# Recurrent heads of a hybrid decoder step: where the scores, the memory tiles and the sample scores stand in each engine's order

**Profiler page.** One profiled execution on the slowest core, in us unless ns is written; L12 is line 12 of the kernel. 1 busy time (PEld: TensorE's weight loads), 2 busy tenths in 40 slices (PEclk: granted clock), 3 DMA queues, 4 the chain that ended last, 5 costly groups with the idle time before them and its releaser, 6 DMA issues.

```text
span 1420.4 us, 20112 instructions
## 1 busy us (share of the span) xinstructions
PE 1181.1 (83%) x7943; PEld 1028.1 (72%) x7943; DVE 585.8 (41%) x1105; ACT 488.6 (34%) x883; POOL 397.5 (28%) x200
## 2 busy tenths in 40 slices
PE   5668868558885688857978899996999999999998
PEld 3668768558774455534667798672699999998997
DVE  0345456887576533345441313545133333430000
ACT  4332223333244244440001444332145555543122
POOL 2212201212220233331112231552044444444442
PEclk9888677789896678875579999997799999999999
DMA  3222111123130122224416111475033333323232
GB/s 117 65 52 70 46 45 30 38 60 98 31 104 0 45 81 87 90 77 150 134 30 237 45 60 45 142 268 193 6 89 96 96 89 89 89 85 97 74 96 86
DMA packets 165331, 121.82 MB, mean 86 GB/s; under 512 B 7383, under 2 KB 154421, under 8 KB 164974
## 3 DMA queue, kind: packets, MB, share of 16 engines
q1 hardware_dynamic: 149536, 96.35, 22.5%
q10 hardware_dynamic: 12848, 14.08, 3.0%
q0 software_dynamic: 2880, 10.49, 2.7%
HBM read 111.81 MB, written 9.27 MB: 85 GB/s over the span
## 4 chain that ended last, share of the span: by engine, by line
PE 67%; DVE 15%; ACT 6%; issue 6%; DMA 2%; POOL 1%; ACTq 1%; DVEq 0%; POOLq 0%; SPq 0%
PE PS L237 41%; PE PS L912 4%; PE PS L1853 3%; PE PS L387 2%; PE PS L1342 1%; PE PS L1112 1%; DMA raw<-in_w_out 1%; PE PS L2306 1%; ACT ikc L470 1%; PE PS L249 1%; PE PS L1813 1%; PE PS L1799 1%; PE PS L1194 1%; DVE rw L314 1%; DVE tk L581 1%
## 5 line engine op out<-in xcount | busy, mean ns | idle before, releaser
L237 PE MATMUL PS<-ahi,whi 128*128 128x260 f32 (+1 forms) x1456 | 312.3, 297 | 39.7 <-DVE alo L274 18.6
L1600 POOL TENSOR_TENSOR wlo<-raw,whi 128x1024 fp32r<-128x1024 f32 x84 | 201.0, 2393 | 424.3 <-ACT whi L831 424.3
L237 PE MATMUL PS<-alo,whi 128*128 128x260 f32 (+1 forms) x1456 | 302.7, 291 | 0.0
L237 PE MATMUL PS<-ahi,wlo 128*128 128x260 f32 (+1 forms) x1456 | 302.1, 290 | 0.0
L237 PEld LDWEIGHTS PS<-ahi,whi 128*128 128x128 f32 (+1 forms) x1456 | 235.6, 198 | 44.7 <-issue 18.1
L237 PEld LDWEIGHTS PS<-alo,whi 128*128 128x128 f32 (+1 forms) x1456 | 234.7, 197 | 0.0
L237 PEld LDWEIGHTS PS<-ahi,wlo 128*128 128x128 f32 (+1 forms) x1456 | 233.5, 196 | 0.0
L831 ACT CAST whi<-raw 128x1024 fp32r<-128x1024 f32 x108 | 113.2, 1049 | 317.5 <-PE PS L237 295.6
L2690 POOL TENSOR_TENSOR wlo<-raw,whi 128x1024 fp32r<-128x1024 f32 (+1 forms) x31 | 73.1, 2360 | 312.9 <-ACT whi L2728 312.9
L2433 DVE SCALAR_TENSOR_TENSOR PS<-ub,cw,PS 128x512 f32<-128x512 f32 x44 | 33.2, 755 | 157.3 <-ACT PS L2411 157.3
L845 POOL TENSOR_TENSOR wlo<-raw,whi 128x1024 fp32r<-128x1024 f32 x18 | 42.7, 2377 | 106.4 <-ACT whi L831 106.4
(11 more groups left out here) (488 smaller groups left out, 1910.4 us busy)
## 6 DMA issues: line engine op xcount, KB each, us to landing
raw<-in_w_up SPq DMA_DIRECT2D x44, 512.0 KB, 3.8
raw<-in_w_in SPq DMA_DIRECT2D x30, 512.0 KB, 3.8
ckv<-in_cache_mem_v SPq DMA_DIRECT2D x8, 1024.0 KB, 6.0
raw<-in_w_down SPq DMA_DIRECT2D x16, 448.0 KB, 3.8
raw<-in_w_ck SPq DMA_DIRECT2D x8, 512.0 KB, 4.2
raw<-in_w_cv SPq DMA_DIRECT2D x8, 512.0 KB, 4.1
raw<-in_w_out SPq DMA_DIRECT2D x8, 512.0 KB, 4.3
ckv<-in_cache_mem_k ACTq DMA_DIRECT2D x4, 1024.0 KB, 11.1
```

The costliest lines, as they stand in the source:

```text
L237: ins = nc.tensor.matmul(out[0:m, half, 0:HALF], w[:, s, k, 0:m], x[:, k0 + k, half * HALF:(half + 1) * HALF], start=(first and k == 0 and ...
L1600: nc.gpsimd.tensor_tensor(wlo[:, s], raw[:, s], whi[:, s].bitcast(F32), ALU.subtract).then_inc(split_full[s], 1)
```

**Timings so far.**

- median of 3 runs: 1425.79 us (1424.74 to 1425.98)
- the profiled execution: 1422.15 us
- span in its trace, first to last instruction: 1420.4 us
- mean granted TensorE clock over the span: 0.871 of full
- first score product of heads 0 to 3 starts at: 480.69, 518.78, 556.05 and 593.42 us
- first low part of y behind the heads starts at: 631.97 us

**Reference program.**

```
s   = einsum('bhtd,bhsd->bhts', q, k) * exp(logd - m_t)
num = einsum('bhts,bhse->bhte', s, v)
den = sum(s, -1)
h   = num / maximum(abs(den), exp(-m_t))
C   = einsum('bhs,bhse,bhsd->bhed', w_s, v, k)      # state after the prompt
n   = einsum('bhs,bhsd->bhd', w_s, k)
y   = sigmoid(o) * rms_norm(h, gain)
```

**Patch.** The same work is put in another order, and three things are moved within a head:

- TensorE issues scores 0 and 1 before the first numerator, and score `st` from then on two steps ahead of its use. Memory tile 4h stands behind score 2, tile 4h + 1 behind the query of sample 2h, tile 4h + 2 behind the row products of the next head, and tile 4h + 3 behind the sum of the squares. The transposes of tile t - 1 now stand directly ahead of tile t (`pe_mem_step`).
- ScalarE's memory work of a step (`act_mem_step`: `kvT` of tile t - 1, the cast of tile t + 1, then the copy out of tile t - 2) stands in four places of a head: behind decay 1, behind decay 3, behind `nst`, and behind `hrs`.
- The query of sample 2h goes in front of memory tile 4h + 1 on TensorE and behind the fourth `dd` on VectorE; that of sample 2h + 1 in front of the row products on TensorE and ahead of y on VectorE. The banks of the two queries alternate between 2 and 3.

No instruction is added or removed on any engine. The order of GpSimd and of SP is what it was.

```diff
 def pe_satt_k(pe, b):
-    nc.tensor.matmul(pe_bank(pe, 2)[:], rowsel[:, b, :], sw[:], ...).then_inc(bank_full[2], 1)
+    nc.tensor.matmul(pe_bank(pe, 2 + b % 2)[:], rowsel[:, b, :], sw[:], ...).then_inc(bank_full[2 + b % 2], 1)
...
+def pe_mem_step(pe, t):
+    if t:
+        pe_mem_back(pe, t - 1)
+    pe_mem_tile(pe, t)
+def act_mem_step(act, t):
+    if t >= 1:
+        act_mem_tile(act, t - 1)
+    if t >= 2:
+        act_mem_out(act, t - 2)
...
 def pe_ml(pe, h):
-    for st in range(NTT + 1):
-        if st < NTT:
-            ... score st, pe_mem_tile(pe, NTT * h + st)
-        if st >= 1:
-            ... numerator and normaliser of st - 1
-        if st < NTT and NTT * h + st >= 1:
-            pe_mem_back(pe, NTT * h + st - 1)
+    pe_ml_score(pe, h, 0)
+    pe_ml_score(pe, h, 1)
+    pe_ml_nd(pe, h, 0)
+    pe_ml_score(pe, h, 2)
+    pe_mem_step(pe, NTT * h)
+    pe_ml_nd(pe, h, 1)
+    pe_ml_score(pe, h, 3)
+    pe_ml_nd(pe, h, 2)
+    pe_satt_k(pe, 2 * h)
+    pe_mem_step(pe, NTT * h + 1)
+    pe_ml_nd(pe, h, 3)
     ... C and n
+    pe_satt_k(pe, 2 * h + 1)
     if h < H - 1:
         pe_ml_rows(pe, h + 1)
+    pe_mem_step(pe, NTT * h + 2)
     pe.wait_ge(hsq_ready, h + 1)
     nc.tensor.matmul(pe_bank(pe, 0)[:], ones[:], hsq[:], ...).then_inc(bank_full[0], 1)
+    pe_mem_step(pe, NTT * h + 3)
...
 def vec_ml(dve, h):
     ...
+    vec_satt_k(dve, 2 * h)
     dve.wait_ge(sig_exp, h + 1)
     ...
     if h < H - 1:
         vec_ml_m(dve, h + 1)
+    vec_satt_k(dve, 2 * h + 1)
     dve.wait_ge(hrs_ready, h + 1)
```

More of the change, by code:

```diff
@@ L1057, in pe_satt_k @@
         def pe_satt_k(pe, b):
-            nc.tensor.matmul(pe_bank(pe, 2)[:], rowsel[:, b, :], sw[:], start=True, stop=True).then_inc(bank_full[2], 1)
+            nc.tensor.matmul(pe_bank(pe, 2 + b % 2)[:], rowsel[:, b, :], sw[:], start=True, stop=True).then_inc(
+                bank_full[2 + b % 2], 1)
         def vec_satt_k(dve, b):
@@ L1064, in vec_satt_k @@
             dve.wait_ge(skv_full[b % 2], 32 * (b // 2 + 1))
-            V(v.tensor_tensor(kprod[:], skv[:, b % 2], rd_bank(dve, 2).unsqueeze(1).to_broadcast([P, 2, MIX]), ALU.mult),
-              bank_read[2])
+            V(v.tensor_tensor(kprod[:], skv[:, b % 2], rd_bank(dve, 2 + b % 2).unsqueeze(1).to_broadcast([P, 2, MIX]), ALU.mult),
+              bank_read[2 + b % 2])
             dve.sem_inc(k_used, 2)
@@ L1185, in pe_ml_rows, with pe_ml_score, pe_ml_nd @@
                                  stop=True).then_inc(bank_full[i], 1)
+        def pe_mem_step(pe, t):
[7 more added lines that the diff above has]
+                act_mem_out(act, t - 2)
+        def pe_ml_score(pe, h, st):
+            n = SEQ - st * P
+            nc.tensor.matmul(pe_bank(pe, 2 + st % 2)[:, 0:n], z_m[:, H + h, st * P:(st + 1) * P],
+                             z_m[:, h, st * P:SEQ], start=True, stop=True).then_inc(bank_full[2 + st % 2], 1)
+        def pe_ml_nd(pe, h, s):
+            nd = PJ[0]
+            n = SEQ - s * P
+            if s == 0 and h >= 1:
+                pe.wait_ge(h_ready, h)
+            pe.wait_ge(wd_ready, NTT * h + s + 1)
+            nc.tensor.matmul(nd[:, 0, s * P:SEQ], mv_tok[:, s, h * DH:(h + 1) * DH], dd[:, s % 2, 0:n],
+                             start=(s == 0), stop=(s == NTT - 1))
+            nc.tensor.matmul(nd[:, 1, s * P:SEQ], ones[:], dd[:, s % 2, 0:n],
+                             start=(s == 0), stop=(s == NTT - 1)).then_inc(nd_done, 1)
         def pe_ml(pe, h):
@@ L1189, in pe_ml @@
                 pe_ml_rows(pe, 0)
-            nd = PJ[0]
-            for st in range(NTT + 1):
-                if st < NTT:
[L1193 to L1196, removed]
-                if st >= 1:
[L1198 to L1206, removed]
-                if st < NTT and NTT * h + st >= 1:
-                    pe_mem_back(pe, NTT * h + st - 1)
+            pe_ml_score(pe, h, 0)
[9 more added lines that the diff above has]
+            pe_ml_nd(pe, h, 3)
             pe.wait_ge(wv_ready, h + 1)
@@ L1243, in act_ml @@
                 if j >= 2:
-                    act_mem_out(act, j - 2)
                     act.wait_ge(nd_done, j - 1)
@@ L1250, in act_ml @@
                 act.sem_inc(dd_ready, 1)
-                if j >= 1:
-                    act_mem_tile(act, j - 1)
+                if st % 2:
+                    act_mem_step(act, NTT * h + st // 2)
             if h >= 1:
@@ L1263, in act_ml @@
             S(a.copy(nst[:, h], rd_bank(act, 1)[0:1, 0:DH]), bank_read[1])
+            act_mem_step(act, NTT * h + 2)
             act.wait_ge(dn_ready, h + 1)
@@ L1274, in act_ml @@
             S(a.activation(hrs[:], hrs[:], ACT.Exp, scale=-0.5), hrs_ready)
+            act_mem_step(act, NTT * h + 3)
         def vec_ml_m(dve, h):
@@ L1446, in pe_mixers @@
                 pe_ml(pe, h)
-                for b in range(2 * h, 2 * h + 2):
-                    pe_satt_k(pe, b)
             pe_mem_back(pe, 15)
@@ L1502, in vec_mixers @@
                 vec_ml(dve, h)
-                for b in range(2 * h, 2 * h + 2):
-                    vec_satt_k(dve, b)
             for h in range(H):
```

**Forecast.** Heads were bound by TensorE, then by a 14.5 us one-at-a-time chain that also costs the clock. At 29.8 + 2.2 = 32.0 us per head, 20.5 is saved: 1422.15 to 1401.6, plus 3.64 for the median, 1405; range 1397 to 1416.

**After the run.** Change in run time: -1.5%.

The changed kernel takes 1403.33 us in the median of 4 runs (1401.31 to 1406.90); the kernel before, run beside it, 1425.26 (1424.61 to 1425.98). The ratio is 0.985, interval 0.982 to 0.987. The forecast was 1405, with a range of 1397 to 1416. The profiled execution took 1401.46 us, span 1399.7, mean granted clock 0.882 (before 0.871).

What follows compares the result with a forecast made beforehand.

Steps and rivals of the forecast that it cites:

- The squares' slack: Beside tile 4h + 2: squares ready at 21.4 us, 1.1 before TensorE ends the tile and comes to their sum.
- The pause: Behind the sum of squares: TensorE has only transposes for 3.4 us, until ScalarE's copy out frees tile 4h + 3's area.
- The clock: Per head: one fall to half clock, in the stretch ahead of tile 4h + 3, costing 2.2 of 2.85 us.
- rival 2: Two clock falls per head, one in C, n, query and rows, one behind the sum of squares: 1417 us; chance 13%.
- The price: Cost of one clock fall: 2.2 us taken of 2.85, from 5.70 us of products at half speed.
- The sum: Heads 0 to 3 at 33.3, 32.0, 32.0 and 33.5 us, gaining 4.8, 5.3, 5.4 and 5.0: together 20.5.
- Behind the heads: After 631.97 us: nothing is moved, so the rest was let follow as it is.
- Gathers and sample scores: On VectorE: sample scores of 2h end ahead of dn; gathers cost nothing, even 2 us of waiting at worst.
- the core of the gain: Beside tile 4h + 2: logarithm, exponential, hb and squares run while TensorE does the tile, ready 1.1 us before it.

Runs made afterwards that it cites:

- the first attempt: Changed kernel with the query of sample 2h + 1 moved from before the row products into the middle of tile 4h + 2: 1407.51 us.
- the triple sum: Changed kernel with VectorE's sum over the head width of sample 2h done three times, in front of dn: 1404.89 us, ratio 0.986.

**Why the prediction was right, and where not.**

**The head, step by step.** Counted from the first score of head 1 (515.28 us):

| | forecast | measured |
|---|---|---|
| tile 4h ends | 7.4 | 7.4 |
| tile 4h + 1 ends | 14.3 | 14.05 |
| C and n end | 16.6 | 16.4 |
| rows end | 19.2 | 19.2 |
| ScalarE starts the logarithm | 18.6 | 18.3 |
| squares ready | 21.4 | 21.1 |
| tile 4h + 2 ends | 22.5 | 23.9 |
| tile 4h + 3 ends | 29.8, 32.0 with the clock | 31.0 |

The order of work was right everywhere, to within 0.3 us up to the rows. Chain and tile do lie side by side. The squares' slack is 2.8, not 1.1, mostly because the tile ended 1.4 later.

**The pause.** Right: 3.16 us against 3.4, ended by the copy out, with the transposes' wait for `kvT` in front. The experiment that moves copies and transposes removes it and gains as much.

**The clock: the step that failed.** The forecast took one fall per head and put it in the pause. The count was right in heads 0 and 1. The place was wrong: in heads 0 to 2 the clock falls behind n, query and rows, and only head 2 has a second fall, 1.3 us behind the end of its pause. It is the first half of rival 2 that happened, with its second half in head 2 alone. Rows 7, from which the place was taken, hold row products, idle time and a sum in one stretch and couldn't tell them apart. The pause isn't harmless for that: in the first attempt above the clock fell at it in all four heads. Why the same pause passes at full clock in three heads of the changed kernel stays open. The price was mis-sized too: 2.2 was taken, from a slow stretch of 5.70 us; the falls in the tile last 3.4 us, the tile ended 1.4 later than forecast, and the head without the fall was 0.9 shorter. The Trainium skill, "TensorE: Matmul & The Clock Gate" (Why this matters for your kernels), warns of idle gaps between bursts of products. The longest idle piece of the pause is 1.84 us here, and such pauses both passed at full clock and were followed by half clock, so the warning alone doesn't decide.

**The sum.** Head 0 took 32.1 against 33.3, heads 1 and 2 31.0 and 32.3 against 32.0 each, head 3 31.35 against 33.5. Head 3 shows the failed step best: without rows it has no fall, and 33.5 - 2.2 = 31.3 is close to the 31.35 that it took, though in part by luck (tile 15 ends at 29.1, not 28.7, and what follows takes 2.2, not 2.6). All in all the heads shrank by 24.6, where 20.5 were forecast, and the late start and the part behind the heads took 3.9 back. The total agrees better than its terms: the profiled execution took 1401.46, forecast 1401.6. That these two lie 0.1 apart is luck: a gain of 4.1 too much in the heads met a loss of 3.9 outside them.

**Behind the heads.** Forecast was that the rest follows as it is. It has one small new cost. VectorE's and GpSimd's timelines of the changed kernel at that place:

```profile
609.89 4.26 DVE L1464 TENSOR_TENSOR alo<-z_m,ahi 128x512 fp32r<-128x512 f32 x4 [5.62 <-ACT ahi L1455]
```

```profile
609.07 2.35 POOL L845 TENSOR_TENSOR wlo<-raw,whi 128x1024 fp32r<-128x1024 f32 x1 [2.49 <-ACT whi L831]
```

Four low parts took 4.26 us, where they took 2.87 before, at 631.97: the last split now runs until 611.42 beside the first of them. That is the 1.4 by which the part behind the heads is longer.

**Gathers and sample scores.** Right: no wait, and 2.5 us of slack shown by the triple sum. What the forecast's working had wrong is the share of the parts: it called chain beside tile "the core of the gain", and tiles and scores without the sample scores gave nothing. Nor did it put a price on the early scores.

**What to carry to other kernels.**

Work laid beside a chain brought nothing here until every engine of the chain was free in the order it is written in; ask of each in-order engine what stands ahead of the next link, since half of a reordering can be worth nothing. When a pause is left, name the instruction that ends it and look whether it was ready long before: two copies moved on ScalarE and two transposes on TensorE brought another 16 us here. Products of few rows or columns can be spread among full ones: that was worth 0.9 us in head 1 of one profiled execution here, and nothing that the medians show.

**What the runs showed of the hardware.**

- TensorE's clock fell while the engine was busy without a gap: in the 4.9 us before the fall it was busy for 4.90, the last 3.7 of them with n (one column), the query (8 of 128 rows) and the rows (4 of 128). Behind the heads it stood at 0.50 from 613.1 to 695.0 us, with TensorE busy for 67.6 of 81.9 us, and from 627.0 to 684.4 without a gap, in products of 8 rows (L1372) and of one column (L1113) alone:

```profile
627.00:684.40 57.40, 57.40 (x160) 36.93 (x160) 28.52 (x45) 0.00 (x0) 11.33 (x12) 0.50 0.47 134
```

- Without the query, n and rows were followed by a fall in one head of three. Which of n, query and rows counts most isn't shown by that; n and rows weren't tried apart with the pause in place.
- Pauses of about 3.2 us between full tiles, with two transposes in them, left the clock at 1.00 in three of four heads of the changed kernel; with the query inside tile 4h + 2 the clock fell within 0.8 us of the end of the same pause in all four.
- A small VectorE operation took longer beside a GpSimd split, and a gather's issue on GpSimd longer beside VectorE: in head 1 of the changed kernel `wcol` (128x4) took 1.17 us beside a split that ends with it at 519.2, and 0.17 at its shortest of the four heads; the gather issued behind it took 1.43 us beside VectorE's `wv`, the next one 0.95. Heads 2 and 3 show the same (1.18 and 1.00 for `wcol`, 1.44 and 1.43 for the gather). That one waits for the other is argued from these times, not tested:

```profile
518.07 1.17 DVE L1322 TENSOR_SCALAR wcol<-wcol 128x4 f32<-128x4 f32 x1
519.28 0.69 DVE L1323 TENSOR_TENSOR wv<-mv_tok,wcol 128x512 f32<-128x512 f32 x1
```

```profile
516.87 2.34 POOL L845 TENSOR_TENSOR wlo<-raw,whi 128x1024 fp32r<-128x1024 f32 x1 [2.48 <-ACT whi L831]
...
519.36 1.43 POOL L1035 DMA_INDIRECT skv<-in_cache_k,rowT  x1
521.10 0.95 POOL L1035 DMA_INDIRECT skv<-in_cache_k,rowT  x1 [0.30 <-issue]
```
